# Attention loads moved to GpSimd's queue, values of the two heads staggered, eight score buffers

### Which function is being tuned?

```python
DILATED_PATTERNS = ((128, 1), (512, 4), (2048, 16))
...
    # dilated_branch, for one (window, dilation)
    sc = jnp.einsum("brhnqe,brhnke->brhnqk", qb, kb).astype(jnp.float32) * (e ** -0.5)
...
    sc = jnp.where(mask, sc, NEG)
    m = jnp.max(sc, axis=-1, keepdims=True)
    p = jnp.exp(sc - m)
    den = jnp.sum(p, axis=-1, keepdims=True)
    o = jnp.einsum("brhnqk,brhnke->brhnqe", p, vb.astype(jnp.float32)) / den
    lse = (m + jnp.log(den))[..., 0]
...
    # mixer_ab
    wts = jax.nn.softmax(jnp.stack(lses, 0), axis=0)
    yb = jnp.sum(wts[..., None] * jnp.stack(outs, 0), axis=0)
```

### What does the change do?

The eight loads of a pair, issued by SyncE before, are issued by GpSimd, in its own queue, at the same tiles and under the same waits. TensorE's program was, at each even n: scores n+2 and n+3, then values n-2 and n-1. Now it is scores n+2 and n+3, then in a pair's dilation-16 part values n and n+1; in the tiles values n (first head), and the second head's half a step later, so that the order there is 16 | 18 17 | 19 20 | 22 21 | 23 24, with scores between at each bar. `b_pr` has eight buffers, and ScalarE's and VectorE's waits on `pv` are put in terms of the new order (`pv_at`); the first head's `near_far` comes one slot earlier in VectorE's program.

```diff
--- before.py
+++ after.py
@@ -21,7 +21,7 @@
 NCH = 2 * FF // 128
 EPS = 1e-6
 NSLAB = 3
-NPR = 6
+NPR = 8
 ARENA = 196608
 
 
@@ -304,6 +304,11 @@
             return c, j % 2, 16, j // 2
         t, r = divmod(j - 16, 4)
         return c, r % 2, 4 if r // 2 else 1, t
+
+    def pv_at(n):
+
+        j = n % 48
+        return n + 1 if j < 16 or j % 4 in (0, 3) else n + 2 if j % 4 == 1 else n
 
     def slot_columns(n):
         c, hh, kind, t = slot(n)
@@ -556,12 +561,16 @@
             P.wait_ge("qt2", 8 * nt)
             scores(0)
             for n in range(0, 192, 2):
+                j = n % 48
                 if n + 2 < 192:
                     scores(n + 2)
-                if n:
-                    values(n - 2)
+                if n and j == 0 or j > 16 and j % 4 == 0:
                     values(n - 1)
-            values(190)
+                values(n)
+                if j < 16:
+                    values(n + 1)
+                elif j % 4 == 2:
+                    values(n - 1)
             values(191)
 
         def ffn(l):
@@ -783,7 +792,7 @@
             def prob(n):
                 c0, c1 = slot_columns(n)
                 A.wait_ge("s_mm", n + 1)
-                A.wait_ge("pv", n - NPR + 1)
+                A.wait_ge("pv", pv_at(n - NPR) if n >= NPR else 0)
                 inc(act(b_pr[n % NPR][:, c0:c1], ps[n % 3][:, c0:c1], AF.Exp, scale=0.125), "pexp")
 
             def far_copy(n):
@@ -1126,7 +1135,7 @@
             def near_far(n):
                 c, hh, _, t = slot(n)
                 v = 8 * c + t
-                V.wait_ge("pv", n + 1)
+                V.wait_ge("pv", pv_at(n))
                 V.wait_ge("bev", 16 * c + 15 + hh)
                 V.wait_ge("ymul", 2 * v - 4)
                 if v >= 3:
@@ -1138,7 +1147,9 @@
             for n in range(192 + 4):
                 if n < 192:
                     mask(n)
-                if 4 <= n < 196 and slot(n - 4)[2] == 4:
+                if n >= 3 and slot(n - 3)[1:3] == (0, 4):
+                    near_far(n - 3)
+                if n >= 4 and slot(n - 4)[1:3] == (1, 4):
                     near_far(n - 4)
 
         def ffn(l):
@@ -1352,7 +1363,37 @@
                     inc(e.tensor_tensor(out=a_t1[i % 2], in0=a_q1[i % 6], in1=a_cst[t % 2][:, 0, :], op=ALU.mult), "qt1")
 
         def attention():
+            def pair(c, i):
+
+                b, h = c % 2, i % 2
+                if i == 0:
+                    inc(e.dma_start(out=b_k[b], in_=qk_scr[4 + c]), f"pair_in{b}", 16)
+                elif i == 1:
+                    inc(e.dma_start(out=b_q[b], in_=qk_scr[c]), f"pair_in{b}", 16)
+                elif i < 4:
+                    inc(e.dma_start(out=b_v16[b][:, 16 * h:16 * h + 16, :],
+                                    in_=v_scr[c, 2048 * h:2048 * h + 2048].rearrange("(p r) e -> p r e", p=128)),
+                        f"v16_in{b}", 16)
+                elif i < 6:
+                    inc(e.dma_start(out=b_v1[b][:, 16 * h:16 * h + 16, :],
+                                    in_=v_scr[c, 2048 * h:2048 * h + 2048].rearrange("(k p) e -> p k e", p=128)),
+                        f"v1_in{b}", 16)
+                else:
+                    inc(e.dma_start(out=b_v4[b][:, 16 * h:16 * h + 16, :].rearrange("p (k r) e -> p k r e", k=4),
+                                    in_=v_scr[c, 2048 * h:2048 * h + 2048]
+                                    .rearrange("(k p r) e -> p k r e", p=128, r=4)), f"v4_in{b}", 16)
+
+            G.wait_ge("qk_out", 128 * nt)
+            G.wait_ge("v_out", 64 * nt)
+            G.wait_ge("ya_out", 64 * nt)
+            G.wait_ge("gya", 4 * nt)
+            for i in range(8):
+                pair(0, i)
             for v in range(32):
+                c, t = divmod(v, 8)
+                if c + 1 < 4:
+                    G.wait_ge("pv", 48 * c)
+                    pair(c + 1, t)
                 G.wait_ge("rex", v + 1)
                 G.wait_ge("nadd", 2 * v + 2)
                 if v >= 4:
@@ -1559,26 +1600,6 @@
                     f"cst_in{t % 2}", 16)
 
         def attention():
-            def pair(c, i):
-
-                b, h = c % 2, i % 2
-                if i == 0:
-                    inc(e.dma_start(out=b_k[b], in_=qk_scr[4 + c]), f"pair_in{b}", 16)
-                elif i == 1:
-                    inc(e.dma_start(out=b_q[b], in_=qk_scr[c]), f"pair_in{b}", 16)
-                elif i < 4:
-                    inc(e.dma_start(out=b_v16[b][:, 16 * h:16 * h + 16, :],
-                                    in_=v_scr[c, 2048 * h:2048 * h + 2048].rearrange("(p r) e -> p r e", p=128)),
-                        f"v16_in{b}", 16)
-                elif i < 6:
-                    inc(e.dma_start(out=b_v1[b][:, 16 * h:16 * h + 16, :],
-                                    in_=v_scr[c, 2048 * h:2048 * h + 2048].rearrange("(k p) e -> p k e", p=128)),
-                        f"v1_in{b}", 16)
-                else:
-                    inc(e.dma_start(out=b_v4[b][:, 16 * h:16 * h + 16, :].rearrange("p (k r) e -> p k r e", k=4),
-                                    in_=v_scr[c, 2048 * h:2048 * h + 2048]
-                                    .rearrange("(k p r) e -> p k r e", p=128, r=4)), f"v4_in{b}", 16)
-
             def store(v):
                 c, t = divmod(v, 8)
                 Q.wait_ge("ymul", 2 * v + 2)
@@ -1588,21 +1609,16 @@
             Q.wait_ge("v_out", 64 * nt)
             Q.wait_ge("ya_out", 64 * nt)
             Q.wait_ge("gya", 4 * nt)
-            for i in range(8):
-                pair(0, i)
             for v in range(32):
                 c, t = divmod(v, 8)
-                if c + 1 < 4:
-                    Q.wait_ge("pv", 48 * c)
-                    pair(c + 1, t)
-                elif t < 2:
+                if c == 3 and t < 2:
                     Q.wait_ge("pv", 144)
                     Q.wait_ge("p_cast", 32)
                     inc(e.dma_start(out=o_w[:, 4 * t:4 * t + 4, :],
                                     in_=woscr[4 * t:4 * t + 4].rearrange("k p n -> p k n")), "wo_in", 16)
-                elif t == 3:
+                elif c == 3 and t == 3:
                     load_o(0)
-                elif t == 6:
+                elif c == 3 and t == 6:
                     Q.wait_ge("yb_out", 16 * 27)
                     load_y(0)
                     load_y(1)
```

### Where does the old version spend its time?

The page is one execution under the profiler, slowest core; times in us unless marked ns, Lnnn a source line. Parts: engine busy times, 40 slices in busy tenths (PEclk is TensorE's granted clock), DMA queues, the critical chain, the costliest instruction groups (busy, mean ns, idle before and its releaser), DMA issues.

```text
span 3708.5 us, 59242 instructions; the slowest of 8 cores (3683.6 to 3708.5 us)
## 1 busy us (share of the span) xinstructions
PE 3143.7 (85%) x16175; PEld 1517.1 (41%) x16432; DVE 2355.9 (64%) x3291; ACT 2187.3 (59%) x3478; POOL 806.0 (22%) x1686
## 2 busy tenths in 40 slices
PE   0588886777857999999999799767658999999999
PEld 0244334444323444444444344534323444444444
DVE  3567775666327777777776366344438777777774
ACT  0576665666017667676664465456657666766663
POOL 1133331322003333332332000000002223222231
PEclk9999996778979999999999899989879999999999
DMA  9699956754996677776753552265573445554442
GB/s 188 129 184 188 178 102 169 154 138 130 270 301 164 173 197 187 182 164 180 198 150 95 177 125 60 76 169 161 156 261 136 128 157 164 161 165 130 155 143 91
DMA packets 365572, 596.81 MB, mean 161 GB/s; under 512 B 90912, under 2 KB 227232, under 8 KB 341024
## 3 DMA queue, kind: packets, MB, share of 16 engines
q1 hardware_dynamic: 288016, 519.59, 46.9%
q0 software_dynamic: 77232, 73.41, 14.6%
HBM read 546.76 MB, written 154.14 MB: 189 GB/s over the span
## 4 chain that ended last, share of the span: by engine, by line
PE 62%; DMA 9%; DVE 9%; ACT 8%; issue 7%; SPq 3%; POOL 0%; DVEq 0%; ACTq 0%; POOLq 0%
PE p_s L374 57%; DVE s_arena L988 5%; ACT s_arena L696 5%; DVE s_arena L996 4%; ACT s_arena L697 3%; PE p_s L373 2%; PE p_pb L374 2%; DMA s_arena<-s_arena 2%; PE p_pb L373 1%; DMA s_arena<-xB 1%; SPq L1656 1%; DMA xA<-s_arena 1%; DMA s_arena<-y_scr 1%; DMA s_arena<-posr 1%; DMA s_rows<-rows 1%
## 5 line engine op out<-in xcount | busy, mean ns | idle before, releaser
L374 PE MATMUL p_s<-s_arena 128*128 128x512 bf16 (+2 forms) x12135 | 2618.1, 381 | 212.3 <-ACT s_arena L697 86.6
L374 PEld LDWEIGHTS p_s<-s_arena 128*128 128x128 bf16 (+1 forms) x12360 | 1166.3, 101 | 1624.1 <-issue 340.9
L996 DVE SCALAR_TENSOR_TENSOR s_arena<-s_arena,s_cols 128x512 f32<-128x512 f32 x1408 | 1052.1, 750 | 464.8 <-ACT s_arena L697 348.7
L696 ACT ACTIVATE s_arena<-p_s 128x512 f32<-128x512 f32 (+4 forms) x1060 | 684.8, 652 | 534.3 <-PE p_s L374 527.8
L696 ACT ACTIVATE s_arena<-s_arena 128x512 f32<-128x512 f32 (+1 forms) x940 | 568.3, 625 | 618.5 <-DMA s_arena<-xA 189.4
L697 ACT ACTIVATE s_arena<-p_s,s_cols 128x512 f32<-128x512 f32 x840 | 638.0, 760 | 51.9 <-PE p_s L374 48.4
L988 DVE TENSOR_TENSOR s_arena<-s_arena 128x512 bf16<-128x512 f32 (+1 forms) x716 | 509.4, 725 | 186.0 <-ACT s_arena L697 85.1
L1387 POOL COPY s_halo<-s_arena 128x2 f32<-128x2 f32 x704 | 310.0, 440 | 1337.3 <-ACT s_arena L696 1331.5
L1384 POOL COPY s_arena<-s_halo 128x2 f32<-128x2 f32 x704 | 244.0, 347 | 795.7 <-DMA xC<-s_arena 661.1
L988 DVE TENSOR_TENSOR s_arena<-s_arena,s_cbf 128x1024 bf16<-128x1024 bf16 (+2 forms) x192 | 162.7, 861 | 138.4 <-ACT s_arena L696 137.8
L996 DVE SCALAR_TENSOR_TENSOR s_arena<-p_s,s_modc,s_arena 128x512 f32<-128x512 f32 x176 | 129.4, 746 | 143.0 <-PE p_s L374 74.2
(11 more groups left out here) (60 smaller groups left out, 1060.3 us busy)
## 6 DMA issues: line engine op xcount, KB each, us to landing
s_arena<-uscr SPq DMA_DIRECT2D x176, 1024.0 KB, 6.9
s_arena<-xT SPq DMA_DIRECT2D x128, 256.0 KB, 6.9
s_arena<-xA SPq DMA_DIRECT2D x128, 256.0 KB, 5.5
s_arena<-xC SPq DMA_DIRECT2D x128, 256.0 KB, 4.0
s_arena<-ada_w POOLq DMA_DIRECT2D x24, 1024.0 KB, 29.6
uscr<-up_w POOLq DMA_DIRECT2D x44, 512.0 KB, 15.2
s_arena<-v_scr SPq DMA_DIRECT2D x24, 768.0 KB, 8.1
xA<-s_arena SPq DMA_DIRECT2D x64, 256.0 KB, 8.6
```

The source lines that it names most:

```text
L374: return e.matmul(out, lhsT=lhsT, rhs=rhs, start=start, stop=stop)
L696: return e.activation(out=out, in_=in_, func=func, scale=scale)
L996: return e.scalar_tensor_tensor(out=out, in0=in0, scalar=s, in1=in1, op0=op0, op1=op1)
```

### What were the times without the change?

| | before |
|---|---|
| time, median of 3 runs | 3716.26 us (3707.14 to 4144.77) |
| the profiled execution's own time | 3710.05 us |
| its span on the slowest core (core 4) | 3708.5 us |
| spans of the 8 cores | 3683.6 to 3708.5 us |
| busy, share of the span | TensorE 85%, VectorE 64%, ScalarE 59%, GpSimd 22% |
| first attention transfers start, chain of waits | 564.87 us |
| 700 to 750 us: TensorE, VectorE, ScalarE busy; granted clock | 37.90, 33.37, 27.73 us; 0.80 |
| 750 to 800 us: the same | 31.44, 23.95, 32.84 us; 0.64 |
| 1200 to 1250 us (ConvFFN): the same | 45.08, 39.15, 34.96 us; 0.97 |

### Did it help?

The edit cost 1.6% of the run time.

The changed kernel is slower: undisturbed executions took 3764.01, 3772.11 and 3785.38 us where the kernel before took 3707.14 and 3716.26 us. The ratio is 1.0155, with a 95% interval of 1.0110 to 1.0201. (One execution of this kernel and two of before, between 3966.85 and 4221.49 us, had cores slowed down as a whole; such executions are in no ratio and no median given here.) The profiled execution took 3764.01 us.

A forecast was written before the change was run, and what follows sets the result against it. The attention was taken as bound by a chain through TensorE, VectorE, ScalarE and the denominator swaps, no engine busy throughout. 27 (swaps) + 10 (value order) - 3 (GpSimd issues, first pair) = 34 us; 3716 - 34 = 3682 us, range 3640 to 3718.

The forecast's parts named there:

- The new order gives VectorE's addition more time: Attention: VectorE's addition gets more time before the next tile's values need its bank; a fifth of 50.3 us gained, 10 us.
- the chain loses 32 us, counted as 27: Attention: five long swaps, together 50.2 us, come down to the median once loads leave SyncE's queue; 32 us, 27 counted.
- sharing the DMA engines stays: Attention: moved loads still share the DMA engines with the swaps, so 27 us are counted in place of 32.
- the 3.6 us taken for a swap that runs alone: Attention: a denominator swap running alone was claimed short, 3.6 us in the median.
- Eight score buffers remove no wait: Attention: eight score buffers were said to remove no wait that the profile rows show; no gain counted.
- GpSimd's issues and the first pair cost 3 us: Attention: load issues between GpSimd's multiplications, and the first pair, whose loads start the stage, were charged 3 us.
- The strongest way to the other side: Attention: late GpSimd loads or held-up multiplications, and longer TensorE waits for VectorE, add up to 50 us: 3766 us.

### Why was the prediction wrong?

The forecast was 3682 us, 34 us faster, in a range of 3640 to 3718 us. The kernel became slower by 1.55%, some 58 us on 3716, outside the range and the other way. The chance of 0.88 for a time within 2% covers the measured ratio, 1.0155 (its interval ends at 1.0201), but from the other side than the forecast; that is no merit of the reasoning.

**The main cause** of the slowdown is the new order of TensorE's value matmuls against ScalarE's unchanged order of the far copies (which empty the PSUM bank for the next values), in the dilation-16 part of each pair. (A slot is one head's turn through scores, exponential, mask and values.) Values of slot n wait for the copy of slot n-2; ScalarE issues that copy behind the exponential of slot n+2; TensorE now puts values n behind scores n+2. That makes a loop in single file of 5.06 us for two slots where it was 2.94 us, and these parts of the four pairs took 166.3 in place of 121.5 us. With the copy issued two slots after its own exponential in place of four, and nothing else changed, the period was 2.93 us and the kernel took 3716.63 us against 3718.84 us of before on the same chip (ratio 0.9996, 0.9985 to 1.0007). With it three slots behind, the period was 3.88 us. With the loads back in SyncE's queue and the new order kept, the loss stayed (ratio 1.0199, 1.0152 to 1.0246).

Point by point:

- *The new order gives VectorE's addition more time, and a fifth of the 50.3 us for which TensorE waited for VectorE is gained, 10 us.* This is the step that failed. It looked at one wait of the value matmuls, for VectorE, and not at the other, for ScalarE's far copies; that one was small before (10.1 us), because the old order left two slots more between. It became 68.8 us. The wait that was to shrink rose as well, to 61.6 us, and with the copies moved up and the loop gone it was 85.1 us. The values now follow their masks more closely, and TensorE waited more for VectorE, not less.
- *The swaps (the transfers that exchange the denominators across partitions) stand behind the loads in SyncE's queue; with the loads elsewhere the chain loses 32 us, counted as 27.* Wrong too, and the larger term. With only this part of the change made the kernel took 3717.19 us against 3718.84 us (ratio 0.9992, 0.9977 to 1.0008), and ScalarE's wait for swaps was 40.3 us against 43.1. With the later pairs' loads left out altogether the gain was about 17 us (3700.92 against 3718.22 us). So even all of the loads' disturbance was worth less than the 27 us, and no part of it that can be measured came from the order within the queue. The sentence that sharing the DMA engines stays was right; its size, taken as 5 of 32 us, was too small. The premise was off as well: the 3.6 us taken for a swap that runs alone is a median among the loads, and without them it was 2.6 us; yet swaps of 8.61, 7.74 and 12.41 us stood on the chain even then, and ScalarE still waited 23.3 us. In the kernel before, the chain also has two swaps of 6.24 and 5.46 us in the last pair, where no next pair's loads are issued. So part of the long swaps was never the loads' doing; whose it was stays open. The Trainium skill, in DMA: Bandwidth & Descriptors, section Issuing engines are not separate DMA queues, says that transfers issued from different engines end up on the same 16 DMA engines and interleave there. The two runs agree.
- *Eight score buffers remove no wait.* No run had eight and six buffers as its only difference. With the new order, the copy moved and eight buffers, the kernel was no faster than before.
- *GpSimd's issues and the first pair cost 3 us.* Not contradicted, and not shown as a sum. From the landing of the last store of queries or keys on the chain to the first exponential it was 11.0 us before and 12.6 us with the loads alone moved; what the issues cost between the multiplications was not measured by itself.
- *The strongest way to the other side: loads late, GpSimd held up, values too close to their masks, 3766 us.* The number is near the measured one (3772.11 us in the median), which is luck: the loads alone cost nothing that can be measured, and with the values just as close to their masks and only the copy moved the loss was gone. The wait for VectorE did grow, but by far less than 50 us, and by itself left the time where it was.

The loop could be seen before any run, with ScalarE's program laid beside the diff of TensorE's. The Trainium skill, in Trainium Architecture — The Big Picture, section Inside one NeuronCore, says that each engine has its own instruction stream and that they meet only through semaphores. The case shows what follows: an instruction waits not only for what it needs, but for what its partner's engine has in front of the thing it needs.

What stays open: with the loads and the order of the change and the copy moved, the tiles took 226.7 us where they took 231.3 with the loads alone moved, and the dilation-16 parts 129.4 where they took 116.1. The difference lies mostly in the later pairs' parts, in which TensorE waited 27.9 us for VectorE against 10.5 with the loads alone moved and 5.7 in the kernel before. The longest of these waits, 7.7 us, comes at the start of the second pair, where VectorE's mask waited for ScalarE and ScalarE for a swap of the pair before. These are single profiles, and the sum of the two gave no measured gain; how much of it is the order's was not isolated.

### What carries over to other kernels?

When one engine's program is put in another order, write the programs of its partners beside it and follow each wait back through what stands in front of the awaited instruction in its own engine's program; a distance of "n-4" on one engine was chosen for an order on another, and both have to move together. A wait that is small in the profile of before can be the one that the new order makes large (10.1 us became 68.8), so all waits of a moved instruction count, not only the largest. And a long transfer in another queue can still delay a short one: before moving it, leave it out once, which bounds what moving can bring.

### What did the runs show of the hardware that was not expected?

The same loads took longer to land from GpSimd's queue, though in fewer packets. The DMA issues over the whole span, of the kernel before:

```profile
s_arena<-v_scr SPq DMA_DIRECT2D x24, 768.0 KB, 8.1
```

and of the changed kernel:

```profile
s_arena<-v_scr POOLq DMA_DIRECT2D x24, 768.0 KB, 11.0
```

The packets in the page, of the kernel before:

```profile
DMA packets 365572, 596.81 MB, mean 161 GB/s; under 512 B 90912, under 2 KB 227232, under 8 KB 341024
```

and of the changed kernel:

```profile
DMA packets 348034, 596.79 MB, mean 159 GB/s; under 512 B 74528, under 2 KB 206752, under 8 KB 323488
```

The same bytes went in 17,538 fewer packets, 16,384 of them from those under 512 B, and a value load still took 2.9 us longer from issue to landing in the median. The queue alone makes this difference: with only the loads moved it was 348035 packets and 10.1 us, and with the loads put back and the new order kept 365571 packets and 8.8 us. An issue held GpSimd for longer where its pattern was finer; the lines of the changed kernel, 575 to 1000 us (count, busy us, mean ns):

```profile
L1378 POOL DMA_DIRECT2D s_arena<-v_scr x6 | 7.2, 1206 | 0.0
...
L1382 POOL DMA_DIRECT2D s_arena<-v_scr x6 | 4.8, 798 | 0.0
L1374 POOL DMA_DIRECT2D s_arena<-v_scr x6 | 3.4, 566 | 0.0
```

Each of these loads moves 2048 rows of 192 values. Those that place single rows (L1378) cost 1206 ns each, those with runs of four rows (L1382) 798 ns, those with runs of 16 rows (L1374) 566 ns.
